# A decoder block with a PEER layer: sixteen DMA writes of gate values move from SyncE's program to ACT's

### What does this kernel compute?

```python
q = (xb @ w_q).reshape(T, PEER_HEADS, 2, PEER_QDIM // 2)
s = jnp.einsum('thpc,hpkc->thpk', q, sub_keys)
top_s, top_i = lax.top_k(s, PEER_TOPK)          # 16 of 128 keys, twice for each head
best_s, best_c = lax.top_k(cand..., PEER_TOPK)  # 16 of the 256 sums
ids = i1 * N_KEYS + i2                          # 128 experts of 16384 for each token
g = jax.nn.softmax(best_s, axis=-1)
act = jax.nn.gelu(jnp.einsum('td,thkd->thk', xb, u_tab[ids]))
out = jnp.einsum('thk,thkd->td', g * act, v_tab[ids])
```

### Which lines change?

`write_gates` and the loop that calls it leave SyncE's program. In `gather`, after the two copies of a hot block that completes a buffer, ACT waits for its own copies and issues the write, on ACT's DMA queue. The write itself (bytes, addresses, semaphore) is the same.

```diff
-            def write_gates(m):
-                sp.wait_ge(gp_free, (m + 1) * (SUB // 4) + BANKS)
-                sp.dma_start(gates[:, :, m, :, :].rearrange("g p c t -> p g (c t)"),
-                             gbuf[m % 2][:, :, :].rearrange("p (g c) t -> p g (c t)", c=GC)).then_inc(gates_out[m % 2], 16)
-
...
                 store_hidden(B)
-                for m in range(HALF // SUB):
-                    if NB + (HOT_SPAN * SUB // HOT * (m + 1) - 1) // DK + 1 == B:
-                        write_gates(m)
...
                     nc.scalar.copy(gbuf[m % 2][:, :, t0:t0 + 4].rearrange("p i t -> p t i"),
                                    ps[:, 4 + e, :].rearrange("p (t i) -> p t i", t=4)).then_inc(gp_free, 1)
+                if (b + 1) * HOT % SUB == 0:
+                    act.wait_ge(gp_free, (n + 1) * HQ + BANKS)
+                    act.dma_start(gates[:, :, m, :, :].rearrange("g p c t -> p g (c t)"),
+                                  gbuf[m % 2][:, :, :].rearrange("p (g c) t -> p g (c t)", c=GC)).then_inc(gates_out[m % 2], 16)
```

### What did one profiled run look like?

One profiled execution on the slowest core, in us unless ns is written; L12 is line 12 of the kernel. 1 busy time (PEld: TensorE's weight loads), 2 busy tenths in 40 slices (PEclk: granted clock), 3 DMA queues, 4 the chain that ended last, 5 costly groups with the idle time before them and its releaser, 6 DMA issues.

```text
span 3456.8 us, 34830 instructions
## 1 busy us (share of the span) xinstructions
PE 3061.6 (89%) x12784; PEld 2340.6 (68%) x12784; DVE 2309.9 (67%) x3565; ACT 1094.1 (32%) x1363; POOL 1563.7 (45%) x1235
## 2 busy tenths in 40 slices
PE   8779699996999988778758999999899989999998
PEld 3436445885777777667646777777677767778887
DVE  1847743877888835556446667676766766777886
ACT  1004323112444465555423222222222222222223
POOL 2959200110000186676634666666566666643330
PEclk9888599998999999888879999999999999999999
DMA  2011001114666557877887667667767767777884
GB/s 110 31 37 49 1 37 55 43 74 164 224 231 224 203 200 256 281 277 259 288 339 278 231 231 255 243 236 252 242 231 245 252 215 245 256 248 261 277 276 153
DMA packets 243961, 692.63 MB, mean 200 GB/s; under 512 B 34512, under 2 KB 100176, under 8 KB 222032
## 3 DMA queue, kind: packets, MB, share of 16 engines
q1 hardware_dynamic: 153680, 421.65, 34.3%
q0 software_dynamic: 90112, 268.76, 23.1%
HBM read 610.62 MB, written 79.69 MB: 200 GB/s over the span
## 4 chain that ended last, share of the span: by engine, by line
PE 49%; issue 16%; DMA 13%; DVE 13%; ACT 4%; another core or an unknown queue 3%; DVEq 2%; SPq 1%; ACTq 0%
PE ps L1511 12%; PE ps L1519 11%; DMA xraw<-in_uX 9%; PE ps L1480 9%; PE ps L1438 5%; PE ps L1275 3%; DMA u_raw<-in_uT 3%; PE ps L1366 3%; DVE hnT L842 3%; DVE ps L1145 2%; ACT hx L682 2%; DVE lx L1100 2%; PE ps L1235 1%; DVE ul L1123 1%
## 5 line engine op out<-in xcount | busy, mean ns | idle before, releaser
L477 POOL DMA_INDIRECT vring<-in_v_tab,idsA x512 | 536.3, 1047 | 699.1 <-DVE ps L1145 604.2
L469 POOL DMA_INDIRECT hsel<-hidden,idsE x512 | 595.5, 1163 | 149.2 <-issue 148.6
L1145 DVE SCALAR_TENSOR_TENSOR ps<-vring,hsel,ps 128x1024 f32<-128x1024 f32 x508 | 652.3, 1284 | 9.7
L1100 DVE TENSOR_TENSOR lx<-xraw,hx 128x2048 fp32r<-128x2048 f32 x128 | 311.5, 2434 | 348.6 <-ACT hx L682 315.0
L1480 PE MATMUL ps<-hx,xh 128*128 128x512 f32 x1024 | 427.6, 418 | 127.2 <-DVE lx L1100 126.9
L1511 PE MATMUL ps<-xh,uh 128*128 128x512 f32 x1024 | 423.3, 413 | 74.0 <-DVE ul L1123 42.8
L1511 PE MATMUL ps<-xh,ul 128*128 128x512 f32 x1024 | 418.7, 409 | 16.0 <-issue 15.8
L1511 PE MATMUL ps<-xl,uh 128*128 128x512 f32 x1024 | 418.8, 409 | 14.0 <-issue 13.6
L1480 PE MATMUL ps<-lx,xh 128*128 128x512 f32 x1024 | 418.4, 409 | 0.0
L1480 PE MATMUL ps<-hx,xl 128*128 128x512 f32 x1024 | 414.7, 405 | 0.0
L1519 PE MATMUL ps<-vh,wl 128*128 128x512 f32 x1024 | 404.7, 395 | 0.0
(11 more groups left out here) (183 smaller groups left out, 4713.4 us busy)
## 6 DMA issues: line engine op xcount, KB each, us to landing
xraw<-in_uX SPq DMA_DIRECT2D x128, 1024.0 KB
u_raw<-in_uT SPq DMA_DIRECT2D x128, 512.0 KB
v_raw<-in_v_tab SPq DMA_DIRECT2D x128, 512.0 KB
hidden<-hst SPq DMA_DIRECT2D x128, 256.0 KB
gates<-gbuf SPq DMA_DIRECT2D x16, 2048.0 KB, 13.1
gt<-gates SPq DMA_DIRECT2D x32, 1024.0 KB
wqbuf<-in_w_q SPq DMA_DIRECT2D x16, 512.0 KB, 3.3
hsel<-hidden,idsE POOLq DMA_INDIRECT x512
```

Of the source, the lines that this page charges most:

```text
L469: nc.gpsimd.indirect_dma_start(out=hsel[:, n, k:k + 1], out_offset=None, in_=hidden_items[n // PT], in_offset=bass.IndirectOffsetOnAxis(ap ...
L477: nc.gpsimd.indirect_dma_start(out=vring[q % VS][:, :], out_offset=None, in_=v_rows, in_offset=bass.IndirectOffsetOnAxis(ap=idsA[:, n, k:k ...
L1100: nc.vector.tensor_tensor(lx[hb % 2][:, :, :], xraw[:, hb % 2, :, :], hx[hb % 2][:, :, :].bitcast(F32), ALU.subtract).then_inc(lx_ready, 1)
L1145: nc.vector.scalar_tensor_tensor(out=bank2(6), in0=vring[q % VS][:, :], scalar=w, in1=bank2(6), op0=ALU.mult, op1=ALU.add).then_inc(cb_don ...
```

### How fast was the old version?

| | us |
|---|---|
| median of 3 runs | 3457.49 (3452.35 to 3460.77) |
| the profiled execution | 3458.65 |
| its span in the trace | 3456.8 |
| writes of gates: 16, first and last issue | 1252.0 and 1732.2 |
| PE busy | 3061.6 (89%) |
| DVE, POOL, ACT busy | 2309.9, 1563.7, 1094.1 |

### What happened to the run time?

The edit saved 1.6% of the run time.

The changed kernel takes 3402.07 us (median of 8 runs, 3392.13 to 3417.59) where the kernel before takes 3457.08 on the same chip (8 runs, 3447.81 to 3465.72): a ratio of 0.9843 (95% interval 0.9823 to 0.9864), 47 to 61 us less. The forecast was 3387 with a range from 3352 to 3436. The profiled execution took 3398.68, its span is 3396.7.

A forecast was written before the change was run, and what follows sets the result against it. TensorE's waits for ACT's copies and late loads were taken to bound the 458.7 us stretch making and writing gates. Gains of 65 us there and 7 in the next two blocks took 3458.65 to 3387 us, range 3352 to 3436.

The forecast's parts named there:

- Where the cost lay: The 458.70 us stretch of 21 blocks where gates are made and written; everything behind starts earlier as it shortens.
- The wait for the landing: In the stretch, ACT's 78.5 us of waiting for writes to free their buffers go; a landing takes about 13 us.
- The late loads: Loads of xraw no longer queue behind the write on SyncE; they land near 7.6 us after issue, not 16.4.
- The sum: Stretch at the pace of write-free blocks plus ACT's 13 us: 394 us; 72 us off in all, 3387; chance 0.55.
- rival A: Loads stay late beside the early write, held for odd m; only 43 us gained, 3416 us; chance 0.22.
- ACT's wait and issue: Waiting for its last copy and issuing costs ACT 0.9 us a write, 13 us for 14 in the stretch.
- Rival D: ACT is held 7.06 us at each of 16 write issues, making the kernel slower, 3486 us; chance 0.08.
- The two blocks behind: The two blocks after the stretch, 40.50 us, both carry a write now, one of them later; 7 us go.
- The floors: DMA work of 353 us and POOL's 349 us limit the stretch; as a rival, about 3360 us, chance 0.11.
- The marks named ahead: Signs of being right: no ACT wait for gates, clock above 0.93, lx idle under 20 us, loads within 10 us.

The follow-up runs named there:

- The run with long runs: The changed kernel with gates laid out in DRAM so each partition writes one run of 16 KB instead of 32 of 512 bytes: 3413.27 us.
- the run meant as a milder form: The changed kernel with odd writes listed on ACT behind evict and the cast after it: 3389.73 us, ratio 0.9839 to the kernel before.

### Why was the prediction right, and where it was off?

**Where the cost lay.** Right. The stretch gives 459 - 416 = 43 us and the two blocks behind it 40.6 - 31.5 = 9 (means of the profiles), 52 of the 55 by which the medians differ.

**The wait for the landing.** Right: the 78.5 us are gone, and the run with only the early issue loses them too. The landing was put at about 13 us, read from an even write; odd ones take 21.1, which costs nothing, because their buffers are wanted later still.

**The late loads.** This is the mis-sized term. The sum let every block run like one without a write, 394 us for the stretch; it took 416.6. I had taken the landing near the low end, 7.6 us; behind odd writes it is 9.1 to 13.0, and the packets show the first 3 to 6 us of such a write passing alone even on its own queue. (How much of the delay is that lump's, and how much that of the rest beside the loads, was not separated.) That is rival A's mechanism, in half of the writes, and A had named the odd ones. Moved out of the loads' way, the odd writes leave a stretch of 391.8 us: that takes away the 23 us between sum and measurement. That it came out so near 394 owes something to chance, since POOL then limits where loads did before, and the sum had no term for POOL, for which TensorE idles 18.4 us in the change already.

**ACT's wait and issue.** Taken as 0.9 us, measured some 0.7; 14 of them are 10 us instead of 13. Rival D did not come: no issue of the change took over 0.38 us, though its write makes the DMAs behind it wait. The hold that D feared does occur: in the run with ACT's late writes one issue of 16 took 8.31 us, and ACT's next cast stood 5.70 us behind it.

**The two blocks behind.** 7 us were forecast, 8 measured in the first profile.

**The floors.** Not reached by the change itself. The run with long runs shows that the DMA work was no floor in it; the run with more work on POOL shows that POOL's list is next.

**The marks named ahead.** Right: no wait for gates, the clock at 0.94 (over 0.93). Off: idle time for `lx` 36.2 us (under 20 was said), three blocks in 58 to 62 us (56) and single ones in 16 to 25 (18), loads on ACT up to 13.0 us after their issue (10), a DMA share of 0.85 (0.9).

### What carries over to other kernels?

Put a DMA that frees a buffer where its data is ready, even if a computing engine has to issue it: here some 10 us of ACT, 0.7 for each write, bought back the 43.2 us that TensorE had idled for seven landings. Then look at what is issued within the next 5 us: the 2 MB writes went first as a lump, in runs of 512 bytes and of 16 KB alike, so place such a write where no load on the critical path is due. A queue of its own paid only where nobody needed the write soon, since there its rest took turns and landed later. Check in the trace where an issue really went: two runs put it behind `evict` in ACT's list, and it left ahead of it. After the first wait is gone, measure the stage again before the next change: the cut in rows brought 11 us of stretch with the old writes, and 17 when POOL, which it relieves, had come to set the pace.

### What did the runs show of the hardware?

- A 2 MB write of 512-byte packets kept the 16 DMA engines nearly to itself for about 5 us (3 to 6 in the seven odd writes), with stores and loads of another queue issued and waiting; only then did the queues alternate (151 packets against 159 in 3 us). In runs of 16 KB a write did the same (90.0% against 2.5% in 4 us).
- On its own queue beside loads a write landed after 21.1 us (odd writes of the change), on the shared queue, ahead of the loads, after 13.1 (even writes of before).
- A DMA issue in ACT's list went out before instructions that stand ahead of it there had begun: 0.7 us ahead of `evict` and 1.7 ahead of the cast (the run meant as a milder form), 1.65 us ahead of `evict` (ACT's late writes). A wait for its own last copy, as in the change, holds it back until the copy is done (1370.42 and 1370.44).
- The pauses at a drain on POOL lasted up to 7.0 us, 82.0 us for 14 (the run with more work on POOL).
- The groups' length differs by 15 us between executions of the same program, not all on one chip (1585.0 to 1600.3 in three profiles of the change); the spans of these three differ by as much.
